# A hybrid decoder step on Trainium2: state-space work moved between engines, and one key/value projection in three rounded passes

### What does this kernel compute?

```python
def rms_norm(x, g):
    return x * lax.rsqrt(jnp.mean(x * x, -1, keepdims=True) + RMS_EPS) * g

def ssm_mixer(u, h0, lam_re, lam_im, b, c, d_skip, log_step, w_glu, b_glu):  # 64 groups, 64 states, 16 channels
    step = jnp.exp(log_step)[:, None]
    mag = jnp.exp(lam_re * step)
    ar, ai = mag * jnp.cos(lam_im * step), mag * jnp.sin(lam_im * step)
    ...                                     # b scaled to bbar by (a - 1) / lambda
    # h[t] = a * h[t-1] + bbar @ u[t]       (complex, a scan along the sequence)
    # y[t] = real(c @ h[t]) + d_skip * u[t]
    g = jax.nn.gelu(y)
    return g * jax.nn.sigmoid(g @ w_glu + b_glu), h[-1]

def mem_kv(mem, g_in, w_kv, k_g):           # once for each layer; w_kv is 1024 x 2048
    kv = (rms_norm(mem, g_in) @ w_kv).reshape(1, 256, 2, 4, 256)
    return rms_norm(kv[:, :, 0], k_g), kv[:, :, 1]
```

### What was edited?

In the state-space stage, VectorE's copies of `U` and half of those of `Q` go to ScalarE; the gain that was multiplied in with `U` is folded into the input matrix by GpSimd (`pool_gain`) and into the skip vector. ScalarE also writes the decay rows, and GpSimd the zeros of two tiles. The exponential's polynomial, the squarings and a copy of powers use fewer VectorE instructions. Layer 0's key scaling goes from GpSimd to VectorE (`v_key`), placed among its setup work. The parameter rows that the setup needs are loaded ahead of the others, under their own semaphore. For layer 1, the turned memory is made ahead of the gated output, both it and the weights are split into a rounded part and a remainder, each unit is multiplied in three rounded passes, and units 1, 2, 5 and 6 are loaded into a place beside the ring. The first split of the query weights is moved ahead on ScalarE.

```diff
@@ -199,25 +199,31 @@
...
+        item("par", 0)
+
+        ASIDE = (1, 2, 5, 6)
 
         def plan_kv(l, j, slot=None):
             item("kv", l, j)
-            unit("kv", l, j, slot=slot)
-            ends()
+            if l == 0 or j not in ASIDE:
+                unit("kv", l, j, slot=slot)
+                ends()
...
@@ -258,8 +264,10 @@
                     for h in range(2):
                         item(name, 2 * j + m, h)
                 ends()
+        plan_turned_mem(1)
         plan_resid("glu")
-        plan_memkv(1)
+        for j in range(8):
+            plan_kv(1, j)
...
         def sp_params(sp):
 
+            q = S("ld_row")
+            sp.dma_start(lstep[0:GP, :], a["ssm_log_step"][0].rearrange("(g r) -> g r", r=2)).then_inc(q, 16)
+            sp.dma_start(lrow[0:GP, 0, :], a["ssm_lambda_re"][0].rearrange("(g r) p -> g (r p)", r=2)).then_inc(q, 16)
+            sp.dma_start(lrow[0:GP, 1, :], a["ssm_lambda_im"][0].rearrange("(g r) p -> g (r p)", r=2)).then_inc(q, 16)
+            sp.dma_start(drow[0:G, 0:GC], a["ssm_d"][0].rearrange("(g c) -> g c", c=GC)).then_inc(q, 16)
+            sp.dma_start(drow[0:G, GC:], a["norm_mix_g"][0].rearrange("(g c) -> g c", c=GC)).then_inc(q, 16)
             q = S("ld_par")
-            for r, name in ((0, "norm_mix_g"), (16, "norm_mem_g"), (32, "norm_memin_g"), (48, "norm_ffn_g")):
...
@@ -608,6 +622,12 @@
             L.settle()
             L.did(nc.gpsimd.memset(Sr[:, :, 0:1], 0.0))
             L.settle()
+            for h in range(2):
+                L.settle()
+                L.did(nc.gpsimd.memset(Kp[h][:, :, 0:7 * GC], 0.0))
+            L.settle()
+            L.did(nc.gpsimd.memset(D0[:, :, 0:1], 0.0))
+            L.settle()
             L.did(nc.gpsimd.memset(Si[:, :, 0:1], 0.0), "consts_ready")
 
 
@@ -666,10 +686,10 @@
             f = [1.0]
             for k in range(1, 9):
                 f.append(f[-1] / k)
-            L.ts(out, r, f[8], f[7], ALU.mult, ALU.add)
-            for k in range(6, -1, -1):
-                L.tt(out, out, r, ALU.mult)
-                L.ts(out, out, f[k], None, ALU.add)
+            L.ts(out, r, f[8], None, ALU.mult)
+            for k in range(7, 0, -1):
+                L.stt(out, out, f[k], r, ALU.add, ALU.mult)
+            L.ts(out, out, f[0], None, ALU.add)
...
         def v_params_early(L):
-            L.need("ld_par", 16 * N_PAR)
+            L.need("ld_row", 16 * N_ROW)
...
         def v_params_turned(L):
 
-            b = full(L, ("par", 0))
-            free(L, ("par", 0), nc.vector.tensor_copy(gcol[:, 0:82], b[:, 0:82]))
             b = full(L, ("par", 1))
             lr, li, st = [prm[:, i] for i in range(3)]
             L.cp(lr, b[:, 0:GP], dep=False)
             L.cp(li, b[:, GP:2 * GP], dep=False)
             L.cp(st, b[:, 2 * GP:3 * GP], dep=False)
             L.cp(gainU, b[:, 96:160], dep=False)
-            free(L, ("par", 1), nc.vector.tensor_copy(Dd[0:GC], b[0:GC, 160:224]))
+            L.settle()
+            free(L, ("par", 1), nc.vector.tensor_tensor(Dd[0:GC], b[0:GC, 160:224], gainU[0:GC], ALU.mult))
+
+        def v_columns(L):
+
+            b = full(L, ("par", 0))
+            free(L, ("par", 0), nc.vector.tensor_copy(gcol[:, 0:82], b[:, 0:82]))
 
         def v_states_turned(L):
...
@@ -761,8 +785,7 @@
                        apw[:, 0, k].unsqueeze(1).to_broadcast([P, k, GP]),
                        apw[:, 1, k].unsqueeze(1).to_broadcast([P, k, GP]), w, w2)
             for s in range(8):
-                L.cp(arev[:, 0, s], apw[:, 0, 7 - s], dep=(s == 0))
-                L.cp(arev[:, 1, s], apw[:, 1, 7 - s], dep=False)
+                L.cp(arev[:, :, s], apw[:, :, 7 - s], dep=(s == 0))
 
         def v_bbar(L):
...
             L.tt(fi, fi, t3, ALU.mult)
-            L.need("ld_b", 16 * N_B)
+            L.need("b_gained", 2)
...
 
             mg, sn, cs, t1, t2, t3 = [prm[:, i] for i in range(4, 10)]
-            for _ in range(3):
-                L.tt(mg, mg, mg, ALU.mult)
+            for i in range(3):
+                L.tt(mg, mg, mg, ALU.mult, sem="decays" if i == 2 else None)
 
             def square():
                 L.tt(t1, cs, cs, ALU.mult)
-                L.tt(t2, sn, sn, ALU.mult)
-                L.tt(t3, cs, sn, ALU.mult)
+                L.tt(t2, sn, sn, ALU.mult, dep=False)
+                L.stt(sn, cs, 2.0, sn, ALU.mult, ALU.mult)
                 L.tt(cs, t1, t2, ALU.subtract)
-                L.ts(sn, t3, 2.0, None, ALU.mult)
             for _ in range(3):
                 square()
...
@@ -827,6 +848,11 @@
                        cs.unsqueeze(2).to_broadcast([P, GP, k]), sn.unsqueeze(2).to_broadcast([P, GP, k]), w, w2)
                 if j < 5:
                     square()
+
+        def pool_gain(L):
+            L.need("ld_b", 16 * N_B)
+            for i in range(2):
+                L.did(nc.gpsimd.tensor_tensor(braw[:, i], braw[:, i], grow, ALU.mult), "b_gained")
 
         def pool_qb(L, k, parts=range(2)):
 
@@ -903,29 +929,11 @@
                 L.did(nc.scalar.activation(ub[0:NCC, :, s, :], x8[0:NCC, s, :].rearrange("p (g c) -> p g c", g=16),
                                            ACT.Copy, scale=r8[0:NCC, s:s + 1]), "x8_used" if s == CH - 1 else None)
 
-        def v_turned(L, k):
-
-            if k == 1:
-                L.need("mk_out", 16 * 4)
-            for i in range(4):
-                b = full(L, ("U", k, i))
-                g0 = 16 * k + 4 * i
-                free(L, ("U", k, i), nc.vector.tensor_tensor(
-                    Uq[k % 2][i], b[:, 0:4 * NCC].rearrange("p (g n) -> p g n", g=4),
-                    gainU[:, g0:g0 + 4].unsqueeze(2).to_broadcast([P, 4, NCC]), ALU.mult))
-            for i in (0, 2):
-                b = full(L, ("Q", k, i))
-                free(L, ("Q", k, i), nc.vector.tensor_copy(
-                    Qt[:, i // 2, 4 * (i % 2):4 * (i % 2) + 4].rearrange("p g n -> p (g n)"), b[:, :]))
-
         def v_states(L, k):
 
             gs = slice(BG * k, BG * k + BG)
             if k == 0:
                 L.need("consts_ready", 1)
-                L.settle()
-                for h in range(2):
-                    L.did(nc.vector.memset(Kp[h][:, :, 0:7 * GC], 0.0))
 
             def taps(h):
...
@@ -940,9 +948,6 @@
                         o4[:, :, 7 * GC:8 * GC], b[0:GC, :].rearrange("p (g n) -> p g n", g=4)[:, :, 0:GC],
                         skip[:, 8 * h + i % 2:8 * h + 8:2], ALU.add))
 
-            L.cp(D0, prm[:, 4, gs].unsqueeze(2).to_broadcast([P, BG, NC]))
-            L.settle()
-            L.did(nc.vector.memset(D0[:, :, 0:1], 0.0))
             W = [full(L, ("W", k, i))[:, 0:4 * NCC].rearrange("p (g n) -> p g n", g=4) for i in range(4)]
 
             fr_, fi_ = tA[:, 0:512].rearrange("p (g n) -> p g n", g=BG), tA[:, 512:].rearrange("p (g n) -> p g n", g=BG)
@@ -963,8 +968,9 @@
             taps(1)
             D0f = D0.rearrange("p g n -> p (g n)")
             L.settle()
+            L.need("decay_rows", k + 1)
             L.did(nc.vector.tensor_tensor_scan(tB[:, 0:512], D0f, tA[:, 0:512], 0.0, ALU.mult, ALU.add))
-            L.did(nc.vector.tensor_tensor_scan(tB[:, 512:], D0f, tA[:, 512:], 0.0, ALU.mult, ALU.add))
+            L.did(nc.vector.tensor_tensor_scan(tB[:, 512:], D0f, tA[:, 512:], 0.0, ALU.mult, ALU.add), "scanned")
             L.tt(fr_, w_, Rr[:, gs], ALU.mult)
...
@@ -976,13 +982,24 @@
             L.cp(fst[:, 0, gs], Sr[:, :, NC])
             L.cp(fst[:, 1, gs], Si[:, :, NC])
 
-        def a_q(L, k):
+        def a_turned(L, k):
 
             s = nc.scalar
-            for i in (1, 3):
+            if k == 1:
+                L.need("mk_out", 16 * 4)
+            for i in range(4):
+                b = full(L, ("U", k, i))
+                free(L, ("U", k, i), s.activation(Uq[k % 2][i], b[:, 0:4 * NCC].rearrange("p (g n) -> p g n", g=4), ACT.Copy))
+            for i in range(4):
                 b = full(L, ("Q", k, i))
                 free(L, ("Q", k, i), s.activation(
                     Qt[:, i // 2, 4 * (i % 2):4 * (i % 2) + 4].rearrange("p g n -> p (g n)"), b[:, :], ACT.Copy))
+
+        def a_decay(L, k):
+
+            L.need("decays", 1) if k == 0 else L.need("scanned", k)
+            L.did(nc.scalar.activation(D0[:, :, 1:], prm[:, 4, BG * k:BG * k + BG].unsqueeze(2).to_broadcast([P, BG, NC - 1]),
+                                       ACT.Copy), "decay_rows")
 
         def a_taps(L, k):
 
@@ -1067,9 +1084,7 @@
             t = nc.tensor
             pe.wait_ge(S("ident_ready"), 1)
             pe.wait_ge(S("par_rows"), 1)
-            pe.wait_ge(S("ld_par"), 16 * N_PAR)
...
+            b = fill(pe, ("par", 0))
+            filled(("par", 0), t.transpose(b[:, 0:82], prow[0:82, :], ident[0:82, 0:82]))
         def pe_states(pe):
             t = nc.tensor
             pe.wait_ge(S("ld_hc"), 16 * N_HC)
...
+        memT1 = rounded("memT1_hi_r", "arena", KT * NM, 4352)[:].rearrange("p (f m) -> p f m", f=KT)
```

(249 more changed lines are left out.)

13 lines of the change are left out of this document (2 added, 11 removed).

### Where does the old version spend its time?

How to read it: one execution, slowest core, us unless ns; L and a number is a source line. 1 busy time by engine, 2 the same in 40 slices (tenths; PEclk the granted TensorE clock), 3 DMA queues, 4 the chain that set the end, 5 groups by cost and what they waited for, 6 DMA issues and landing times.

```text
span 2069.5 us, 35299 instructions
## 1 busy us (share of the span) xinstructions
PE 1884.0 (91%) x14950; PEld 1735.3 (84%) x14950; DVE 1041.5 (50%) x1758; ACT 712.2 (34%) x1157; POOL 182.8 (9%) x239
## 2 busy tenths in 40 slices
PE   5597799987999999999999998888888999999998
PEld 4486797965999999998999986644774999999998
DVE  6979633463543334335888428631464444334422
ACT  5032323332433333224444327520433243333311
POOL 1555000010000000002000000330000000000000
PEclk9798899998999999999999999998999999999999
DMA  6154225452333322321122331596234142333221
GB/s 183 41 112 91 53 97 180 167 169 97 82 102 88 94 81 76 105 84 42 62 82 84 97 104 37 186 273 198 82 130 156 41 123 81 85 97 96 79 90 44
DMA packets 217872, 215.79 MB, mean 104 GB/s; under 512 B 17484, under 2 KB 201112, under 8 KB 215704
## 3 DMA queue, kind: packets, MB, share of 16 engines
q1 hardware_dynamic: 199640, 140.38, 23.6%
q0 software_dynamic: 17120, 70.13, 10.4%
q10 hardware_dynamic: 992, 3.54, 0.5%
HBM read 198.00 MB, written 11.83 MB: 101 GB/s over the span
## 4 chain that ended last, share of the span: by engine, by line
PE 60%; DVE 9%; DMA 4%; ACT 2%; issue 1%; POOL 0%; DVEq 0%; ACTq 0%; SPq 0%; POOLq 0%
PE ps L1667 49%; PE ps L2476 3%; DMA arena<-in_cache_swa_v_dram 2%; DVE arena L642 2%; PE ps L1401 1%; DMA arena<-in_cache_mem_v_dram 1%; DVE arena L2718 1%; ACT arena L2748 1%; DMA arena<-in_cache_swa_k_dram 1%; DVE ring_r L2395 1%; PE ps L2877 1%; PE ps L2465 1%; PE ps L1981 1%; PE ps L2812 1%; PE ps L2417 1%
## 5 line engine op out<-in xcount | busy, mean ns | idle before, releaser
L1667 PE MATMUL ps<-h_ffn_r,w_parts_r 128*128 128x272 f32 x3328 | 557.3, 288 | 1.5 <-DVE w_parts_r L1660 1.5
L1667 PEld LDWEIGHTS ps<-h_ffn_r,w_parts_r 128*128 128x128 f32 x3328 | 469.9, 188 | 2.0 <-DVE w_parts_r L1660 1.9
L1667 PE MATMUL ps<-h_lo_r,w_parts_r 128*128 128x272 f32 x1920 | 379.9, 288 | 0.9 <-DVE act_lo_r L1759 0.9
L1667 PEld LDWEIGHTS ps<-h_lo_r,w_parts_r 128*128 128x128 f32 x1920 | 294.9, 188 | 1.3 <-DVE act_lo_r L1759 1.3
L1654 ACT ACTIVATE w_parts_r<-ring 128x2048 fp32r<-128x2048 f32 (+1 forms) x76 | 128.5, 1691 | 342.9 <-PE ps L1667 342.8
L1775 DVE TENSOR_TENSOR arena<-ps,rstd 128x272 f32<-128x272 f32 (+1 forms) x176 | 69.1, 435 | 286.5 <-PE ps L1667 286.5
L1660 DVE TENSOR_TENSOR w_parts_r<-ring,w_parts_r 128x2048 fp32r<-128x2048 f32 (+1 forms) x76 | 152.9, 2011 | 119.6 <-ACT w_parts_r L1654 118.9
L620 DVE TENSOR_TENSOR arena<-arena 128x32 f32<-128x32 f32 (+7 forms) x238 | 139.0, 593 | 22.3 <-ACT arena L2076 14.6
L1667 PE MATMUL ps<-act_lo_r,w_parts_r 128*128 128x272 f32 x704 | 145.2, 288 | 0.0
L1667 PE MATMUL ps<-h_hi_r,ring_r 128*128 128x272 f32 x640 | 135.1, 293 | 0.0
L642 DVE RECIPROCAL arena<-arena 128x544 f32<-128x544 f32 (+3 forms) x42 | 115.6, 2753 | 11.3 <-ACT arena L2066 7.8
(11 more groups left out here) (418 smaller groups left out, 3379.1 us busy)
## 6 DMA issues: line engine op xcount, KB each, us to landing
ring<-in_ffn_w_in_dram SPq DMA_DIRECT2D x88, 512.0 KB, 5.0
ring<-in_ffn_w_out_dram SPq DMA_DIRECT2D x16, 1408.0 KB, 6.4
ring<-in_attn_w_qkv_dram SPq DMA_DIRECT2D x18, 1024.0 KB, 5.0
ring<-in_mem_w_kv_dram SPq DMA_DIRECT2D x16, 1024.0 KB, 5.4
arena<-in_cache_mem_k_dram POOLq DMA_DIRECT2D x16, 1024.0 KB, 8.7
arena<-in_cache_mem_v_dram POOLq DMA_DIRECT2D x16, 1024.0 KB, 5.4
ring<-in_mem_w_q_dram SPq DMA_DIRECT2D x8, 1024.0 KB, 5.2
ring<-in_mem_w_o_dram SPq DMA_DIRECT2D x8, 1024.0 KB, 5.2
```

The lines of the kernel that those rows point to most:

```text
L1667: last = [t.matmul(outs[h], wp[:, k, cs], x[:, half(h)], start=start and n == 0, stop=stop and n == 2) for h in range(2)]
```

### What were the times without the change?

| quantity | before |
|---|---|
| time, median of 3 runs | 2065.3 us (2061.62 to 2065.79) |
| the profiled execution: its time / its span | 2071.28 us / 2069.5 us |
| TensorE busy | 1884.0 us (91%) |
| VectorE busy | 1041.5 us (50%) |
| ScalarE busy | 712.2 us (34%) |
| GpSimd busy | 182.8 us (9%) |
| mean granted TensorE clock | 0.956 of full speed |
| transferred | 215.79 MB, mean 104 GB/s |

### What was predicted before the run?

VectorE was taken to bound setup and the state-space blocks, TensorE everything from the key/value projection on. State-space 13 us plus projection 12 us gave 25 us less, so 2040 us, range 2022 to 2056.

### Faster or slower?

Change in run time: -1.0%.

The changed kernel took 2044.85 us (median of 4 runs, 2043.07 to 2049.36), where the kernel before, run beside it, took 2065.55 us. The ratio is 0.9899, 95% interval [0.9877, 0.9921]: 1.0% faster, 20.7 us. The forecast was 2040 us, 2022 to 2056.

A forecast was written before the change was run, and what follows sets the result against it.

The forecast's parts named there:

- VectorE limits setup and the state-space blocks, and what is won there reaches the end: Setup and state-space blocks: VectorE busy 38.09 and 38.35 of 40 us; TensorE limits from the key/value projection on.
- The state-space half gives 13 us: State-space part: VectorE loses some 14 us net, counted as 13 us because of ScalarE's in-order program and key-scaling waits.
- some 5 us of small instructions: Exponentials, squarings and copies: VectorE loses about 28 small instructions at 0.265 us, at most 7 us, taken as 5.
- 5 us of key scaling: Work added to VectorE: four times a small reciprocal and two passes over 256 columns, about 5 us in all.
- The copies and decay rows are worth their duration, 14.6 us: State-space part: VectorE loses sixteen copies of U (7.1 us), eight of Q (5.1) and four of decay rows (2.4).
- The projection gives 12 us: Layer 1's key/value projection: three rounded passes and earlier parts, less some cost of feeding the units, give 12 us.
- 13 less for three passes: Layer 1's product: 384 rounded matmuls take 45 us in place of 58.5 us with key transposes, 13 us less.
- 3 for earlier parts: Before layer 1's projection: turned memory and query split made earlier may give 3 us more.
- 4 lost to feeding: Layer 1's projection: eight units must arrive, be rounded and subtracted at 5.6 us each, costing some gain back.
- The price of a rounded matmul: Layer 1's projection: one of 272 columns takes 0.124 us, so one of 256 about 0.117 us.
- VectorE stalls in key scaling, waiting for TensorE and the store: Strongest opposing case: these stalls, and projection units waiting for splits, eat both gains; near 2075 us, no chance given.

### Why was the prediction right in its sum and wrong in its parts?

The main cause: the kernel is 20.7 us faster mainly because VectorE no longer copies `U` and half of `Q` out of TensorE's banks in the state-space stage. With those copies alone put back, the kernel took 2060.14 us in place of 2044.85 (0.996 of the time before in place of 0.9899), and the stage behind began 15.2 us later. The three-pass projection gave nothing: with it alone put back to float32 the kernel took 2042.15 us (0.9881).

- **VectorE limits setup and the state-space blocks, and what is won there reaches the end.** Right. The gated output starts 24.6 us earlier (242.0 to 217.4) and layer 0's feed-forward 28.6 us earlier; at the end 20.7 us are left, with 6 us lost in a stretch that differs by up to 12 us from profile to profile where the code is the same.
- **The state-space half gives 13 us: 14.6 us of copies and decay rows, some 5 us of small instructions, less 5 us of key scaling.** Mis-sized; it gave 24.6. The forecast priced instructions and left out three other things. The copies also held a bank: TensorE had waited 11.11 us for VectorE to free it, with the state-space products behind, and VectorE then had waited for those; its idle time in the blocks fell from 14.5 to 8.6 us. The earlier parameter rows let VectorE start at 9.20 in place of 13.21 us, 4.0 us that the forecast did not count. And taking key scaling off GpSimd made VectorE's stretch shorter, not longer: with the scaling put back on GpSimd, VectorE had 6.4 us less to do, yet its setup lasted 78.7 in place of 76.9 us and the next stage began 3.5 us later.
- **The copies and decay rows are worth their duration, 14.6 us.** Near in size for another reason. With the copies of `U` and `Q` alone put back, the blocks grew by 6.7 us of VectorE's work and 7.9 us of its waits. The work was less than the copies' own 11.5 us, because VectorE, no longer held up, now meets GpSimd: the first block's six products of 128x512 took 4.32 us before and 8.79 us after, GpSimd now running beside them. The decay rows seem to have won little: with the copies back but the decay rows still on ScalarE the blocks took 129.1 us, against 129.8 before.
- **The projection gives 12 us: 13 less for three passes, 3 for earlier parts, 4 lost to feeding.** Wrong as built. The price of a rounded matmul was right: 0.117 us was forecast, and in the run with the splits moved ahead, at the full clock, 48 took 5.73 us, 0.12 us each. The 13 us were too many all the same. They compare 45 us of matmuls alone with 58.5 us that also held the key transposes and a start at a granted clock of 0.79; unit against unit, at the full clock, it is 5.73 us in place of 6.91, 9.4 us in eight units. The Trainium skill's page on FP8 and Floating Point Precision, section "TensorE Precision Notes", says that true float32 goes through the array in four passes; by that, three passes would take three quarters, and the trace shows 0.83. The earlier parts gave more than forecast, 6.7 us. What was mis-sized most is the feeding, put at 4 us. VectorE's program put four of the splits behind a copy that waits for the product before, so TensorE paused four times, 12.3 us in all, the granted clock fell behind the pauses (0.50 in the 5 us behind one of them, 0.90 over the whole product), and the product took 66.1 us from first to last start in place of 58.5. With the split put ahead of that copy the pauses fell to 3.3 us, the product took 50.7 us and the kernel 2034.3 us, ratio 0.9841 [0.9813, 0.987].
- **VectorE stalls in key scaling, waiting for TensorE and the store.** This way to a slower kernel did not come about in layer 0, where the waits list shows VectorE waiting for no key sum; the one such wait, 4.2 us, lies in layer 1. The other half of it did: four of the projection's eight units waited for their split, behind the copy of the turned key, and that ate the projection's gain.

So the sum came out near the forecast by luck: a state-space gain nearly twice as large as forecast met a projection gain of none. The copies put back account for 15.2 of the 24.6 us and the key scaling for 3.5; the rest, about 6 us, is read from the traces alone (4.0 us of it the earlier start) and was not tried by itself. If these parts add up, about 2 us are left for the decay rows and the small instructions together, where the forecast had 2.4 and 5; why so little is open.

### What carries over to other kernels?

A copy out of a matmul bank on an engine that works in order cost two things here: its work (6.7 us), and the waits that came of the bank being held behind everything that stood ahead of the copy (7.9 us); look at what the matmul engine does next with a bank before pricing the copy. When a product is split into rounded passes, the passes are worth only what their feed allows (here nothing with 12.3 us of pauses, some 11 us of the stretch with 3.3): put the split of the next unit ahead of any instruction that waits for the current product. And a gain in the sum can hide two halves of which one gives nothing, so put each back alone.

### What did the runs show of the hardware?

VectorE and GpSimd slowed each other here, and it depended on where the operands lay. In the changed kernel six products of 128x512 with both inputs in on-chip memory took 8.79 us while GpSimd ran and 4.39 us when it did not; a GpSimd instruction of one kind went from 1.10 to 1.91 us. Timelines of VectorE, then of GpSimd:

```profile
95.34 1.80 DVE L640 TENSOR_TENSOR arena<-ps,arena 128x256 f32<-128x256 f32 x4
...
106.45 8.79 DVE L640 TENSOR_TENSOR arena<-arena 128x512 f32<-128x512 f32 x6
...
185.19 1.80 DVE L640 TENSOR_TENSOR arena<-ps,arena 128x256 f32<-128x256 f32 x4
...
195.89 4.39 DVE L640 TENSOR_TENSOR arena<-arena 128x512 f32<-128x512 f32 x6
```

```profile
96.52 1.10 POOL L876 TENSOR_TENSOR mk<-arena 128x512 f32<-128x512 f32 x1
...
105.41 1.91 POOL L876 TENSOR_TENSOR mk<-arena 128x512 f32<-128x512 f32 x1
```

The products that read one input from a matmul bank took 1.80 us for four both at 95 us, beside GpSimd, and at 185 us, without it. The Trainium skill's page SBUF — State Buffer, section "Who interferes with whom", says that a VectorE instruction with two inputs in SBUF contends with a GpSimd instruction that reads SBUF, and one with at most one such input, outside the modes that use both ports, does not; both halves agree with these rows.
